# Hybrid streaming encoder layer on one core: the mixer loop's first inputs loaded inside the sample stage, half of the output weights' low halves in the mixer loop, spatial turns after the second weight pass

## What was changed

*Spatial turns.* The wait for the parameters, the four transposes and the two small products become a function `set_up`, called inside `project_first` after pass k = 1.

*First inputs.* A class `MixerFirst` allocates the mixers' `band`, `bc0`, `tok0`, `xc0`, `inter0`, `qa0`, `qb0` and `k_t` from where the sample stage's `v_in` begins. ScalarE issues their loads in the sample stage: `band` (1280 KB) and `bc` (768 KB) once `attend(1)` is done, `xc` (384 KB) and `tok` (640 KB) once `attend(2)` is done, both right after the square of yz and ahead of `keep_probs(3)`; `qa`, `k_t` (512 KB), `qb` and `inter` at the end of its program. Their issues at the start of the mixers go. Six semaphores are kept over the seam.

*Output weights.* ScalarE waits for all eight tiles and makes the high halves of k = 7 and 6 ahead of `keep_probs(3)`, the other six after it, in descending k. VectorE makes the low halves 7, 6, 5, 4 in the sample stage and 0 to 3 at the start of the mixers, two before `add_columns(0)` and two after. TensorE waits for these four ahead of the fifth k of the first output product (`w_out_low`).

```diff
             def project_first():
...
+                    if k == 1:
+                        set_up()
...
             turn(0)
-            pe.wait_ge(s_par, 16 * 4)
-            for g in range(H):
-                last = t.transpose(aux[:, g * P:(g + 1) * P], ws_in[:, g, :], c["ident"][:])
-            last.then_inc(s_setps, 1)
-            pe.wait_ge(s_set, 1)
-            t.matmul(f_ps[:, 0:H * TS], repeat, raw[0:TS, 1536:1536 + H * TS], start=True, stop=True)
-            t.matmul(f_ps[:, H * TS:H * TS + H], repeat, bs_rows, start=True, stop=True).then_inc(s_setps, 1)
             for n in range(NTT):
...
-            keep_probs(3)
+            p_stored(act)
+            act.wait_ge(E["pv_done"], 2)
+            m_first.wide(act, S)
+            act.wait_ge(E["pv_done"], 3)
+            m_first.rows(act, S)
             act.wait_ge(E["w_loaded"], 16 * KD)
             act.wait_ge(E["scores"], NG)
-            for k in range(KD):
+            for k in range(KD - 1, KD - 3, -1):
                 a.activation(w_hi[:, k, :], w_raw[:, k, :], ACT.Copy).then_inc(E["w_high"], 1)
+            keep_probs(3)
+            for k in range(KD - 3, -1, -1):
+                a.activation(w_hi[:, k, :], w_raw[:, k, :], ACT.Copy).then_inc(E["w_high"], 1)
+            act.wait_ge(E["pv_done"], NG)
+            m_first.heads(act, S)
...
-            for k in range(KD):
-                dve.wait_ge(E["w_high"], k + 1)
+            for k in range(KD - 1, 3, -1):
+                dve.wait_ge(E["w_high"], KD - k)
                 v.tensor_tensor(w_lo[:, k, :], w_raw[:, k, :], w_hi[:, k, :], ALU.subtract).then_inc(E["w_low"], 1)
...
-            load_xc(0)
-            load_tok(0)
-            load_q(0)
-            sp.dma_start(k_t[:, :, 0:512], S["ka"][:, :, 0:512]).then_inc(s_k[0], 16)
             load_v(0)
...
+                    elif hf == 0 and q == 4:
+                        pe.wait_ge(E["w_out_low"], 4)
...
-            transfer_bc(act, 0)
-            act.dma_start(band[:], rel_tile(S, slice(0, P), slice(0, BAND))).then_inc(E["band_loaded"], 16)
             act.dma_start(gate[:], S["mix_gate"][:, 1, :]).then_inc(E["gate_loaded"], 16)
...
-            add_columns(0)
-            dve.wait_ge(E["band_loaded"], 16)
+            dve.wait_ge(m_first.s_band, 16)
             v.memset(band[0:64, :, BAND - 64:BAND], -NEG).then_inc(E["setup_dve"], 1)
             v.memset(band[64:128, :, 0:64], -NEG).then_inc(E["setup_dve"], 1)
             dve.wait_ge(E["setup_dve"], 8)
+            for k in range(2):
+                v.tensor_tensor(w_lo[:, k, :], w_raw[:, k, :], w_hi[:, k, :], ALU.subtract).then_inc(E["w_out_low"], 1)
+            add_columns(0)
+            for k in range(2, 4):
+                v.tensor_tensor(w_lo[:, k, :], w_raw[:, k, :], w_hi[:, k, :], ALU.subtract).then_inc(E["w_out_low"], 1)
...
+    def wide(self, act, S):
+        act.dma_start(self.band[:], rel_tile(S, slice(0, P), slice(0, BAND))).then_inc(self.s_band, 16)
+        act.dma_start(self.bc0[:], S["bc"][0, 0:3].rearrange("r h t -> (r h) t").partition_broadcast(P)).then_inc(self.s_bc, 16)
+
+    def rows(self, act, S):
+        act.dma_start(self.xc0[:], S["xc"][:, :, 0:P]).then_inc(self.s_xc, 16)
+        act.dma_start(self.tok0[:], S["tok"][0:P, :]).then_inc(self.s_tok, 16)
```

64 lines of the change are left out of this document (46 added, 18 removed).

## The computation

```python
h = rmsnorm(x) * (1 + scale1(c)) + shift1(c)
proj = h @ w_in          # columns for four mixers: band attention, mLSTM, SSD, gMLP
x = x + gate1(c) * (concat(A, B, C, D) @ w_out)
h2 = rmsnorm(x) * (1 + scale2(c)) + shift2(c)
x = x + gate2(c) * ((silu(causal_dwconv3(h2 @ w_gate)) * (h2 @ w_up)) @ w_down)
```

```python
wm = w_s * jnp.tril(jnp.ones((SPAT, SPAT), w_s.dtype))
f = jnp.einsum('gts,bnsgc->bntgc', wm, vp) + b_s.T[:, :, None]
```

## The kernel as it stood

| | |
|---|---|
| runs, us | 2946.29, 2948.57, 2946.82 |
| median, us | 2946.82 |
| the profiled execution, us | 2952.49 |
| its span in the trace, us | 2950.8 |
| TensorE busy | 2804.7 us, 95% of the span |
| VectorE, ScalarE, GpSimd busy | 1338.0, 981.1, 257.4 us |
| mean granted TensorE clock | 0.973 of full |
| sample stage | from about 764 to 865 us |

### Profiler output for the unedited kernel

The page is one execution under the profiler, slowest core; times in us unless marked ns, Lnnn a source line. Parts: engine busy times, 40 slices in busy tenths (PEclk is TensorE's granted clock), DMA queues, the critical chain, the costliest instruction groups (busy, mean ns, idle before and its releaser), DMA issues.

```text
span 2950.8 us, 42018 instructions
## 1 busy us (share of the span) xinstructions
PE 2804.7 (95%) x16271; PEld 2504.5 (85%) x16271; DVE 1338.0 (45%) x2610; ACT 981.1 (33%) x1700; POOL 257.4 (9%) x412
## 2 busy tenths in 40 slices
PE   4999999999759999997999999999999999999998
PEld 2888889999637777776999998799999888999987
DVE  3433334332356656564333345444343454544446
ACT  2333234332323545454222224322222433222234
POOL 0100000000033434330000000000000000000000
PEclk7999999999779999998999999999999999999999
DMA  9343334121655444434322225532222453322345
GB/s 325 127 147 133 111 116 154 67 75 69 183 169 172 142 137 131 137 101 127 101 65 64 64 89 160 164 108 79 64 64 64 145 174 109 116 77 71 100 131 185
DMA packets 320987, 355.40 MB, mean 120 GB/s; under 512 B 20692, under 2 KB 261990, under 8 KB 320658
## 3 DMA queue, kind: packets, MB, share of 16 engines
q1 hardware_dynamic: 316308, 348.52, 37.2%
q10 hardware_dynamic: 4544, 5.04, 0.5%
HBM read 285.63 MB, written 70.10 MB: 121 GB/s over the span
## 4 chain that ended last, share of the span: by engine, by line
PE 51%; DVE 1%; DMA 1%; issue 0%; ACT 0%; SPq 0%; POOL 0%; DVEq 0%; POOLq 0%; ACTq 0%
PE acc_ps L3152 15%; PE acc_ps L3108 12%; PE acc_ps L3110 12%; PE acc_ps L3109 12%; PE acc_ps L3163 1%; DMA f_mid<-in_f_w_down 0%; DVE f_h_lo L3418 0%; DVE f_h_lo L3512 0%; DMA f_raw<-in_f_w_down 0%; DVE f_y L3445 0%; DVE f_xr L3439 0%; DVE f_h_lo L3421 0%; PE acc_ps L3200 0%; DVE f_prod L3433 0%; ACT f_h_hi L3280 0%
## 5 line engine op out<-in xcount | busy, mean ns | idle before, releaser
L3108 PE MATMUL acc_ps<-f_h_hi,f_w_hi 128*128 128x384 f32 (+1 forms) x2112 | 689.0, 326 | 3.0 <-DVE f_w_lo L3362 2.8
L3109 PE MATMUL acc_ps<-f_h_lo,f_w_hi 128*128 128x384 f32 (+1 forms) x2112 | 688.5, 326 | 0.0
L3110 PE MATMUL acc_ps<-f_h_hi,f_w_lo 128*128 128x384 f32 (+1 forms) x2112 | 688.4, 326 | 0.0
L3362 DVE TENSOR_TENSOR f_w_lo<-f_raw,f_w_hi 128x1024 fp32r<-128x1024 f32 x242 | 296.6, 1226 | 649.0 <-ACT f_w_hi L3238 646.2
L3238 ACT ACTIVATE f_w_hi<-f_raw 128x1024 fp32r<-128x1024 f32 x242 | 256.7, 1061 | 801.7 <-PE acc_ps L3110 533.1
L3108 PEld LDWEIGHTS acc_ps<-f_h_hi,f_w_hi 128*128 128x128 f32 x2112 | 396.9, 188 | 4.1 <-DVE f_w_lo L3362 3.0
L3109 PEld LDWEIGHTS acc_ps<-f_h_lo,f_w_hi 128*128 128x128 f32 x2112 | 397.0, 188 | 0.1
L3110 PEld LDWEIGHTS acc_ps<-f_h_hi,f_w_lo 128*128 128x128 f32 x2112 | 397.0, 188 | 0.0
L3152 PE MATMUL acc_ps<-f_w_hi,f_mid_hi 128*128 128x512 f32 x660 | 204.0, 390 | 3.4 <-DVE f_mid_lo L3412 3.4
L959 PE MATMUL p_unit<-w_in_hi,p_ht_hi 128*128 128x512 f32 (+1 forms) x544 | 205.2, 377 | 2.1 <-ACT p_m L519 2.1
L3152 PE MATMUL acc_ps<-f_w_lo,f_mid_hi 128*128 128x512 f32 x660 | 203.9, 390 | 0.0
(11 more groups left out here) (537 smaller groups left out, 4273.5 us busy)
## 6 DMA issues: line engine op xcount, KB each, us to landing
f_raw<-in_f_w_down SPq DMA_DIRECT2D x120, 512.0 KB, 3.5
f_raw<-in_f_w_gate SPq DMA_DIRECT2D x66, 512.0 KB
f_raw<-in_f_w_up SPq DMA_DIRECT2D x66, 512.0 KB, 3.9
c_w_ada<-in_w_ada SPq DMA_DIRECT2D x6, 2048.0 KB
c_late<-in_w_ada SPq DMA_DIRECT2D x12, 1024.0 KB
m_bc<-scratch_bc SPq DMA_DIRECT2D x15, 768.0 KB, 5.0
scratch_tok<-p_m SPq DMA_DIRECT2D x17, 640.0 KB
m_tok<-scratch_tok SPq DMA_DIRECT2D x16, 640.0 KB, 4.8
```

Of the source, the lines that this page charges most:

```text
L3108: t.matmul(dst, hi, h2_hi[:, k, cols], start=(k == 0), stop=False)
L3109: t.matmul(dst, hi, h2_lo[:, k, cols], start=False, stop=False)
L3110: last = t.matmul(dst, lo, h2_hi[:, k, cols], start=False, stop=(k == KD - 1))
L3362: v.tensor_tensor(w_lo[j][:], raw[j][:], w_hi[j][:], ALU.subtract).then_inc(s_lo[j], 1)
```

## Timing with the edit

Change in run time: -0.19%.

| | before | after |
|---|---|---|
| runs in this comparison | 16 | 16 |
| median, us | 2946.78 | 2943.76 |
| lowest to highest, us | 2944.55 to 2954.71 | 2936.24 to 2947.63 |
| ratio, 95% interval | | 0.9981 [0.9974, 0.9987] |
| profiled execution, us | 2952.49 | 2939.15 |

By the ratio the changed kernel is faster by 5.6 us (3.8 to 7.7), against 9.9 forecast; the two medians lie only 3.0 us apart. By the bound of 0.2% (5.9 us) both lie within "no change", though both intervals leave out 1. All runs shown here taken together, 27 of the changed kernel average 2943.7 us and 111 of the kernel before 2948.3: 4.6 us. The two profiled executions differ by 13.3 us, three times that. Most of this document is about where these 13 us lie, and which of them are luck.

The account below looks back on a forecast made before the run. The prediction took TensorE, busy 95% of the span, as the bound, losing time mainly at seams between stages. Terms 3.0 - 1.0 + 7.9 = 9.9 us off 2946.8 gave 2936.9 us, range 2932 to 2942.5.

Parts of the forecast that it names:

- Term 1: Start of the projections: spatial turns after the second weight pass bring TensorE's next turn sooner; 3.0 us gained.
- Term 2: End of the sample stage: four fewer low halves against ScalarE's later attention; 1.0 us lost, ends 3.2 gained, 6 lost.
- The contention: Sample stage: ScalarE's early loads share the DMA engines with the output weights, which arrive 2.5 us later.
- The low clock: Sample stage: after TensorE's longer pause the last attention runs mostly at half clock, about 1.8 us more.
- a dear queue conflict: Rival, sample stage: ScalarE's loads pass before the weights, stage ends 4 to 6 us later; total 2941, chance 0.23.
- Term 3: Start of the mixers: inputs already there, so the first output product comes sooner; 7.9 us gained, ends 4.3 and 9.3.
- the cold TensorE: Mixers' start: after a pause, seven or so of TensorE's first nine output matmuls run at half rate; 1.4 us.

Follow-up runs that it names:

- the second set: Changed kernel run again, unaltered, 11 runs beside the kernel before; median 2944.6 us, ratio to the kernel before 0.9990.
- e3: Changed kernel with GpSimd's gating and value products of tile 0 moved behind VectorE's four low halves; 2942.1 us, ratio 0.9975 to the kernel before.
- e5: Changed kernel run again, unaltered, in another set; 2944.6 us, ratio 0.9990 to the kernel before.
- e6: Changed kernel with the spatial turns back ahead of the first weight pass; 2947.7 us, ratio 0.9996 to the kernel before.
- e10: Changed kernel with GpSimd's mask of tile 2 held back until VectorE has that turn's four maxima; 2942.6 us, ratio 0.9978 to the kernel before.
- e2: Changed kernel with ScalarE copying the last probabilities before its wait for the output weights and the first high halves; 2948.2 us, ratio 0.9994 to the kernel before.
- e9: Changed kernel without the early loads, last probabilities copied first as before, turns and low-half split kept; 2943.9 us, ratio 0.9980 to the kernel before.
- e11: Kernel before with GpSimd's mask of tile 2 held back until VectorE has that turn's four maxima; 2946.0 us, ratio 0.9993 to the kernel before.
- e7: Changed kernel with the mixers' four large early loads issued only after the first two high halves; 2945.5 us, ratio 0.9989 to the kernel before.

## Review

### Why the prediction was half right

*Direction and size.* Faster it is, by 2.9 to 5.6 us, not by 9.9: 2946.82 x 0.9981 = 2941.2 lies in the range (2932.0 to 2942.5), near its upper end; the second set's 0.9990 gives 2943.9, outside. By my own bound the outcome is "within 0.2%", to which I gave 0.17.

*Term 1, the turns: 3.0 forecast, 3.1 measured (an average of traces).* Every step came: first product at 68.8 (68.05), stall of VectorE 3.75 us, k = 3 at 77.6 (76.9), next turn of rows 2 to 3 us sooner, nothing given back until the sample stage.

*Term 2, the end of the sample stage: 1.0 lost forecast, 2.2 lost on average.* Five executions have this stage's code (after, e3, e5, e6, e10). Counted from the weights' issue, in us:

| | attention starts | last addition ends | low halves end | last store issue ends | stage begins |
|---|---|---|---|---|---|
| before | 15.2 | 23.1 | 32.1 | 25.9 | 33.7 |
| forecast | 18.8 | 28.4 | 33.0 | 31.2 | 34.6 |
| after | 17.8 | 29.5 | 34.1 | 31.2 | 35.5 |
| e3 | 18.1 | 27.5 | 32.0 | 32.1 | 35.5 |
| e5 | 18.0 | 27.6 | 32.2 | 31.8 | 35.2 |
| e6 | 19.7 | 31.4 | 36.0 | 33.1 | 37.4 |
| e10 | 18.7 | 28.4 | 32.9 | 32.3 | 35.7 |
| e2 | 15.1 | 22.9 | 27.5 | 34.0 | 37.4 |

In all fourteen profiles the stage begins 1.4 to 1.6 us after the last low half or 3.4 after the end of the last store issue, whichever is later. So in the changed kernel's first profile and in e6 VectorE ended the stage, behind the late attention as forecast. In e3, e5 and e10 the stores did, 1.4 to 2.1 us after VectorE would have; e5's rows:

```profile
857.83 5.31 SPq L1498 DMA_DIRECT2D out_s_c_ssm<-s_ssm  x8
858.95 4.62 DVE L2043 TENSOR_TENSOR w_out_lo<-sample_k,w_out_hi 128x1024 fp32r<-128x1024 f32 x4
866.50 0.35 SPq L2153 DMA_DIRECT2D m_v_in<-scratch_v  x1
```

The step that failed is the price of the stores. I priced the early loads by what they do to one reader, the weights, and left SyncE's issues at their old durations. They grew from 2.7 to 7.8 us and more. On average of the five executions this cost 1.0 us, an estimate from how much later the stage began than 1.4 us after the low halves; without it the stage would begin at 34.9, 1.2 late, nearly the forecast. By e2 it also takes away what an earlier attention would give. The other two prices were right only on average. The contention made the weights 1.5 to 3.4 us late, 2.2 on average (forecast 2.5). The low clock cost 1.5 to 1.8 us between the attention and the last addition in e3, e5 and e10, as forecast (1.8), but 3.8 to 3.9 in the first profile and in e6, since it went on through the products for the new states. My rival of a dear queue conflict (4 to 6 us lost) was too dear and in the wrong place; that its total of 2941 is the measured one is luck, since it takes 3 us too much off in term 2 and adds 4 too much in term 3.

By the Trainium skill (DMA: Bandwidth & Descriptors, section Issuing engines are not separate DMA queues) transfers from several engines' queues run on the same 16 DMA engines, and a second issuing engine saves only issue time. The traces agree, and show that here even that was lost: 8.7 us for four issues in e2, 2.7 in e9.

*Term 3, the mixers' start: 7.9 gained forecast, some 4 gained.* I put VectorE's constants at 1.6 us by the earlier trace rows, measured where GpSimd had nothing to do yet. With the inputs there, GpSimd masks, gates and multiplies at the same time, and the constants take 5.4: 3.8 us too few in this one term. The prediction even names GpSimd's mask as done by then, and takes from it only that the rows are ready. The rest of the chain held (low halves 2.36 and 2.35 us, addition 1.22, maximum to output product 2.5 for 2.1; `y` landed after 5.1 us). Of the 5.5 us that the output product gains against the stage's start, the cold TensorE takes its share, forecast as 1.4: from the output product to turn 1 the kernel before needs 18.5 us, e5 19.9 and the changed kernel's first profile 20.2.

*What became of it.* At the output product the changed kernel is ahead by 3.5 to 4.1 us, counted from the weights' issue (after, e5, e10), and by 1.9 in e6, whose weights came late. By turn 3 it keeps 0.7 us with the collision (e5 129.7 against 130.4) or 2.9 without it (e10 124.0 against e11 126.9). The 0.7 holds 2.1 us of bad luck, by which e5's turn 1 was longer than the kernel before's; without them it would be 2.8. With term 1's 3.1 that makes 3.8 to 6.0 us from pairs of single executions, and the runs' average says 4.6.

*What I could not have read, and what I could.* That the profile of before sat 5.7 us above its median was there to be read; some 2.5 us of that lie in the feed-forward stage (1571.1 us from its first product to the end of the span, 1567.7 to 1568.9 in the thirteen other executions). Its turn 1 with TensorE's wait of 1.40 us was there too. I called everything between the seams work "that only starts earlier or later"; it is not, since who meets whom in the loop depends on when the loop starts.

### What to carry to other kernels

A load moved into a busy stretch is paid for by whoever issues or stores there: look at the durations of the *issues* in the trace, not only at the landings, and run the rest of the change without the early loads before believing in them. When inputs come earlier, every engine that waited for them starts at once, so durations read where its neighbour was idle no longer hold; price GpSimd's operations on top of VectorE's wherever both work in SBUF. And compare two profiles stage by stage from a common event, several times: here one pair showed 13 us, of which 5 were the change.

### What the runs showed of the hardware

- Working on tiles in SBUF, VectorE and GpSimd exclude each other for whole instructions. The 0.69 us addition of two SBUF tiles lasted 2.77 when the mask (2.39) had started 0.16 us ahead of it; when the addition was first, the mask lasted 2.86. A 0.16 us operation on 64 columns lasted 2.09, a pair of copies 1.40 instead of 0.37. The maxima beside the same mask, which read PSUM, kept their 0.42 us, and the memsets their 0.27. In the trace the instruction that is held up isn't idle, it just lasts longer, so no list of waits shows it. The Trainium skill says so (SBUF — State Buffer, section SBUF: two separate sides): the shared port pair is an exclusive lock, held for the instruction, between a GpSimd operation and a VectorE operation with two SBUF inputs or in a mode that uses both ports. These durations agree with it.
- An issue of 128 KB of the convolution state on SyncE lasts 0.7 us where no loads are in flight (before, e9) and 1.9 to 2.2 us with 3.15 MB of ScalarE's loads issued shortly before (2.70 and 7.46 to 8.95 us for four). ScalarE's own issue of the token rows behind its three others lasted 2.8 (e7) to 5.4 us (e10).
- A wait of 1.4 to 1.7 us in a loop that otherwise keeps TensorE busy was followed by 6 to 10 us at a granted clock of 0.50 (1.2 GHz), and the turn was 4 to 6.5 us longer, in all nine executions with the collision; in the same stretch of the five others, without the wait, it stayed at 1.00.
